# Fifth weight unit earlier at the start; stick-breaking outputs formed already transposed

## What was changed

At the start, the fifth unit's load is issued ahead of the loads of p and the vectors instead of behind them, and VectorE makes its low part ahead of q's rotary products. v's chunk is accumulated in banks 6 and 7 instead of 0 and 1, each of its first halves ahead of the transposes of q's tile; the transposes of p take banks 0 and 1, behind the rotary reads of q. ScalarE copies v between the two copies of k, and TensorE's first scores, in banks 6 and 7, wait for that copy.

In the stick-breaking stage the product with v has v as the stationary side and the transposed weights as the moving side. Head j of a pair lands on partitions 64 j to 64 j + 63, the two heads in turn, so that the output stands transposed in its bank. ScalarE writes its high part from there and VectorE its low part. The copies to xn, the eight transposes of xn for these heads and their two splits of four tiles are gone.

```diff
--- before.py
+++ after.py
@@ -301,6 +301,7 @@
         sinkexp_ready = sem("sinkexp_ready")
         orstd_ready = sem("orstd_ready")
         on_ready = sem("on_ready")
+        sb_hi_ready = sem("sb_hi_ready")
         oT_ready = sem("oT_ready")
         ohi_ready = sem("ohi_ready")
         olo_ready = sem("olo_ready")
@@ -490,7 +491,7 @@
                         u += 1
                         if u == RAW:
                             load_trig()
-                        if u == RAW + 1:
+                        if u == RAW + 2:
                             load_vectors()
                 load(U0["pp0"], rows(ple_w_proj[0], 0, 2, 0, D), 2)
                 load_rows("wo0", diff_w_o[0])
@@ -928,14 +929,14 @@
                 ahead(u + 3)
                 for b in range(2):
                     act.wait_ge(pT_ready, b + 1)
-                    act.activation(phi[:, 2 * b:2 * b + 2, :].rearrange("p a c -> p (a c)"), ps[:, 6 + b, :], ACT.Copy)\
+                    act.activation(phi[:, 2 * b:2 * b + 2, :].rearrange("p a c -> p (a c)"), ps[:, b, :], ACT.Copy)\
                         .then_inc(phi_ready, 1)
                 ahead(u + 4)
                 ahead(u + 5)
-                for t in range(T):
-                    copy_k(slice(0, 4), t)
+                copy_k(slice(0, 4), 0)
                 act.wait_ge(rstd_ready, 2)
-                v_copy(0, "qkv0.2", u + 5, 0)
+                v_copy(0, "qkv0.2", u + 5, 6)
+                copy_k(slice(0, 4), 1)
 
                 def at_copy0(s):
                     copy_T(ATd[:, s % 2].rearrange("p k c -> p (k c)"), ps[:, TB, 0:2 * P])
@@ -1079,6 +1080,11 @@
                     n = 2 * (qt + 1) * P
                     copy_T(ETs[:, 0:n], ps[:, TB, 0:n])
 
+                def sb_hi(s):
+                    pr, qt = SB_BLOCKS[s]
+                    act.wait_ge(o_ready, S_AT["S"] + s + 1)
+                    act.activation(ohi[:, pr, qt * P:(qt + 1) * P], ps[:, OB, 0:P], ACT.Copy).then_inc(sb_hi_ready, 1)
+
                 def dil_exp(s):
                     j, qt = DIL_BLOCKS[s]
                     n = 3 * (qt + 1) * P
@@ -1106,14 +1112,14 @@
                 for n in range(3, 5):
                     ahead(IN2[n][2])
                 for s in range(9):
+                    if s > 1:
+                        sb_hi(s - 2)
                     if s:
                         sb_copy(s - 1)
                     if s < 8:
                         sb_sigmoids(s)
-                    if s == 7:
-                        o_hi(0, 4, 8, 0, False)
                     ahead(IN2[5 + s][2])
-                o_hi(0, 4, 9, 1, False)
+                sb_hi(7)
                 preload(4, ACT.Exp)
                 for s in range(9):
                     if s:
@@ -1121,10 +1127,10 @@
                     if s < 8:
                         dil_exp(s)
                     if s == 7:
-                        o_hi(4, 2, 10, 0, False)
+                        o_hi(4, 2, 8, 0, False)
                     ahead(U0["gl2"] + 1 + s)
                 preload(7, ACT.Sigmoid)
-                o_hi(4, 2, 11, 1, False)
+                o_hi(4, 2, 9, 1, False)
                 act.wait_ge(in2_read, in2_count[-1])
                 gates(gb, 8)
                 gates(ga, 0, range(6))
@@ -1505,16 +1511,16 @@
 
 
                 u = U0["qkv0"]
+                ahead(u + 1)
                 for t in range(T):
                     rope_mul(0, t, "qkv0.0", u + 1, 0, 8)
-                ahead(u + 1)
                 ahead(u + 2)
                 for t in range(T):
                     rope_mul(1, t, "qkv0.1", u + 3, 2, 8)
                 ahead(u + 3)
                 for b in range(2):
                     dve.wait_ge(phi_ready, b + 1)
-                    dve.tensor_tensor(plo[:, 2 * b:2 * b + 2, :].rearrange("p a c -> p (a c)"), ps[:, 6 + b, :],
+                    dve.tensor_tensor(plo[:, 2 * b:2 * b + 2, :].rearrange("p a c -> p (a c)"), ps[:, b, :],
                                       phi[:, 2 * b:2 * b + 2, :].rearrange("p a c -> p (a c)").bitcast(F32), ALU.subtract)\
                         .then_inc(plo_ready, 1)
                 dve.tensor_copy(identb[:, :], ident)
@@ -1677,10 +1683,12 @@
                     pair = lambda v: v[:, 0:2 * nk].rearrange("p (j c) -> p j c", j=2)
                     dve.tensor_tensor(pair(sba), pair(sbp), sbc[:, :, SEQ - nk + 1:SEQ + 1], ALU.mult).then_inc(mix_ready, 1)
 
-                def sb_out(s):
+                def sb_lo(s):
                     pr, qt = SB_BLOCKS[s]
-                    dve.wait_ge(o_ready, S_AT["S"] + s + 1)
-                    dve.tensor_copy(xn[:, qt, 2 * pr * HD:(2 * pr + 2) * HD], ps[:, OB, 0:2 * HD]).then_inc(o_read, 1)
+                    cols = slice(qt * P, (qt + 1) * P)
+                    dve.wait_ge(sb_hi_ready, s + 1)
+                    dve.tensor_tensor(olo[:, pr, cols], ps[:, OB, 0:P], ohi[:, pr, cols].bitcast(F32), ALU.subtract)\
+                        .then_inc(o_read, 1)
 
                 def dil_max(s):
                     j, qt = DIL_BLOCKS[s]
@@ -1716,19 +1724,16 @@
                 for s in range(9):
                     if s < 8:
                         sb_block(s)
-                    if s == 7:
-                        o_lo(0, 4, 8, 0, False)
                     ahead(IN2[5 + s][2])
+                    in2_evac(5 + s)
                     if s:
-                        sb_out(s - 1)
-                    in2_evac(5 + s)
-                o_lo(0, 4, 9, 1, False)
+                        sb_lo(s - 1)
                 for s in range(9):
                     if s < 8:
                         dil_max(s)
                         dil_sum(s)
                     if s == 7:
-                        o_lo(4, 2, 10, 0, False)
+                        o_lo(4, 2, 8, 0, False)
                     if s == 8:
                         dil_out(7)
                     ahead(U0["gl2"] + 1 + s)
@@ -1736,7 +1741,7 @@
                         dil_out(s - 1)
                     if s < 7:
                         in2_evac(in2_at["gl1"] + s)
-                o_lo(4, 2, 11, 1, False)
+                o_lo(4, 2, 9, 1, False)
                 for j in range(4):
                     if j % 2 == 0:
                         dve.wait_ge(weights_used, U0["sbup"] + j // 2 + 1)
@@ -2018,7 +2023,7 @@
                 u = U0["qkv0"]
 
                 def chunk_half(base, c, j, t, xwait=None):
-                    tm_half(base + 2 * c + j, t, xhi, xlo, 4, 2 * (c % 2) + t, j == 0, j == 1,
+                    tm_half(base + 2 * c + j, t, xhi, xlo, 4, (0, 2, 6)[c] + t, j == 0, j == 1,
                             None if xwait is None else xwait + 4 * j, k0=4 * j)
 
                 def chunk_piece(u, j, t, a, bank):
@@ -2069,13 +2074,14 @@
                     for t in range(T):
                         chunk_half(u, 1, j, t)
                 for t in range(T):
+                    chunk_half(u, 2, 0, t)
                     qk_T(0, "0q0", t, flat_tiles(t, 4))
-                    chunk_half(u, 2, 0, t)
                 pe.wait_ge(p_loaded, 32)
+                pe.wait_ge(rope_read, 2)
                 for b in range(2):
                     for k in range(2):
                         for t in range(T):
-                            ins = pe.transpose(ps[:, 6 + b, k * SEQ + t * P:k * SEQ + (t + 1) * P],
+                            ins = pe.transpose(ps[:, b, k * SEQ + t * P:k * SEQ + (t + 1) * P],
                                                pst[:, b, t, k * P:(k + 1) * P], ident)
                     ins.then_inc(pT_ready, 1)
                 pe.wait_ge(vecs_loaded, 16 * 13)
@@ -2144,8 +2150,6 @@
                     c, j, t = halves[n]
                     if n == 0:
                         pe.wait_ge(rope_read, 4)
-                    if n == 4:
-                        pe.wait_ge(v_ready, 2)
                     if n == 8:
                         pe.wait_ge(rope_read, 6)
                     for a in parts:
@@ -2156,6 +2160,7 @@
 
                 qkv_piece(0)
                 pe.wait_ge(t_free, 4)
+                pe.wait_ge(v_ready, 2)
                 first_scores0(0)
                 qkv_piece(1)
                 qkv_piece(2)
@@ -2441,11 +2446,11 @@
                     pr, qt = SB_BLOCKS[s]
                     pe.wait_ge(t_free, T_USE[f"2S{s}"] + 1)
                     pe.wait_ge(o_read, S_AT["S"] + s)
-                    for j in range(2):
-                        c = (2 * pr + j) * HD
-                        for k in range(qt + 1):
+                    for k in range(qt + 1):
+                        for j in range(2):
+                            c = (2 * pr + j) * HD
                             n = j * (qt + 1) + k
-                            ins = mm(ps[:, OB, j * HD:(j + 1) * HD], ETs[:, n * P:(n + 1) * P], vb[:, k, c:c + HD],
+                            ins = mm(ps[j * HD:(j + 1) * HD, OB, 0:P], vb[:, k, c:c + HD], ETs[:, n * P:(n + 1) * P],
                                      k == 0, k == qt)
```

(9 more changed lines are left out.)

## What the kernel has to compute

```python
# layer 0
q, k, v = jnp.split(h @ w_qkv, 3, axis=-1)          # 1024 columns each
q = apply_rope(q.reshape(B, S, 2 * H, d), cos, sin)
k = apply_rope(k.reshape(B, S, 2 * H, d), cos, sin)
...
# last block: 8 stick-breaking heads of 64
z = jnp.einsum('bhqd,bhkd->bhqk', q_blk, kt) * scale
log_one_minus = jnp.where(causal, jax.nn.log_sigmoid(-z), 0.0)
suffix = lax.cumsum(log_one_minus, axis=3, reverse=True) - log_one_minus
a = jnp.where(causal, jnp.exp(jax.nn.log_sigmoid(z) + suffix), 0.0)
o_b = jnp.einsum('bhqk,bhkd->bhqd', a, vt)          # then o_b @ w_up_sb
```

## Where the time went without the edit

| | |
|---|---|
| median of 3 runs | 1058.12 us (1058.0 to 1059.3) |
| the profiled execution: time, span | 1057.66 us, 1055.9 us |
| granted TensorE clock | 0.999 |
| TensorE busy | 1040.9 us, 99% of the span |
| VectorE busy | 770.1 us, 73% |
| ScalarE busy | 610.0 us, 58% |
| TensorE's longest wait for another engine | 2.3 us, one time |

### Its profile

The page is one execution under the profiler, slowest core; times in us unless marked ns, Lnnn a source line. Parts: engine busy times, 40 slices in busy tenths (PEclk is TensorE's granted clock), DMA queues, the critical chain, the costliest instruction groups (busy, mean ns, idle before and its releaser), DMA issues.

```text
span 1055.9 us, 15681 instructions
## 1 busy us (share of the span) xinstructions
PE 1040.9 (99%) x5934; PEld 899.2 (85%) x5934; DVE 770.1 (73%) x1073; ACT 610.0 (58%) x933; POOL 69.8 (7%) x135
## 2 busy tenths in 40 slices
PE   9999999999999999999999999999999999999997
PEld 8788888888888878888888888999999988888886
DVE  6977678988887875569988887866665587655654
ACT  6667766666556747666656656733444565544442
POOL 1000110000000024200000000500000000000000
PEclk9999999999999999999999999999999999999999
DMA  8633345655555432445665545664443355565541
GB/s 313 223 119 120 120 160 166 233 180 184 197 187 181 153 116 82 142 157 181 219 199 172 187 172 188 198 200 124 146 142 131 119 174 185 197 201 196 169 149 40
DMA packets 114639, 177.42 MB, mean 168 GB/s; under 512 B 3419, under 2 KB 85524, under 8 KB 114580
## 3 DMA queue, kind: packets, MB, share of 16 engines
q1 hardware_dynamic: 113316, 173.93, 49.4%
q10 hardware_dynamic: 1264, 2.69, 0.7%
HBM read 175.56 MB, written 1.05 MB: 167 GB/s over the span
## 4 chain that ended last, share of the span: by engine, by line
PE 86%; DVE 7%; ACT 4%; DMA 2%; issue 1%; ACTq 0%; POOLq 0%; POOL 0%; DVEq 0%
PE ps L1841 83%; DVE wlo L1209 3%; DMA raw<-in_diff_w_qkv 2%; PE ps L1949 1%; ACT scr L852 1%; PE ps L2367 1%; ACT whi L659 1%; PE ps L2134 0%; PE ps L1995 0%; DVE h L1267 0%; DVE scr L1370 0%; ACT whi L671 0%; PE ps L2494 0%; DVE scr L1359 0%; DVE scr L1354 0%
## 5 line engine op out<-in xcount | busy, mean ns | idle before, releaser
L1209 DVE TENSOR_TENSOR wlo<-raw,whi 128x2048 fp32r<-128x2048 f32 x148 | 337.7, 2288 | 56.4 <-ACT whi L659 56.2
L1841 PE MATMUL ps<-xs,whi 128*128 128x512 f32 (+1 forms) x1536 | 336.2, 352 | 0.0
L1841 PEld LDWEIGHTS ps<-xs,whi 128*128 128x128 f32 x1536 | 267.4, 189 | 39.6 <-issue 1.4
L659 ACT ACTIVATE whi<-raw 128x2048 fp32r<-128x2048 f32 x148 | 280.9, 1908 | 25.1 <-PE ps L1841 14.9
L1841 PE MATMUL ps<-xs,wlo 128*128 128x256 f32 x1248 | 202.4, 283 | 0.0
L1841 PE MATMUL ps<-whi,xs 128*128 128x512 f32 (+1 forms) x576 | 184.3, 396 | 2.6 <-DVE wlo L1209 2.3
L1841 PEld LDWEIGHTS ps<-xs,wlo 128*128 128x128 f32 x1248 | 175.2, 192 | 2.9
L1841 PEld LDWEIGHTS ps<-whi,xs 128*128 128x128 f32 x576 | 107.0, 189 | 23.5 <-DVE wlo L1209 2.6
L1841 PE MATMUL ps<-whi,ohi 128*128 128x512 f32 x368 | 124.6, 397 | 0.0
L1841 PE MATMUL ps<-whi,olo 128*128 128x512 f32 x368 | 122.2, 390 | 0.0
L1841 PE MATMUL ps<-wlo,ohi 128*128 128x512 f32 x368 | 122.0, 390 | 0.0
(11 more groups left out here) (189 smaller groups left out, 996.9 us busy)
## 6 DMA issues: line engine op xcount, KB each, us to landing
raw<-in_ffn_w_up SPq DMA_DIRECT2D x44, 1024.0 KB, 5.1
raw<-in_w_in SPq DMA_DIRECT2D x23, 1024.0 KB, 5.3
raw<-in_ffn_w_down SPq DMA_DIRECT2D x22, 1024.0 KB, 4.9
raw<-in_w_mlp_in SPq DMA_DIRECT2D x16, 1024.0 KB, 5.4
raw<-in_w_mlp_out SPq DMA_DIRECT2D x16, 1024.0 KB, 4.8
raw<-in_diff_w_qkv SPq DMA_DIRECT2D x11, 1024.0 KB, 5.8
raw<-in_ple_w_gate SPq DMA_DIRECT2D x8, 1024.0 KB, 4.8
raw<-in_swa_w_qkv SPq DMA_DIRECT2D x6, 1024.0 KB, 5.6
```

The lines of the kernel that those rows point to most:

```text
L659: act.activation(whi[:, u % RING, :], raw[:, u % RAW, :], ACT.Copy).then_inc(hi_ready, 1)
L1209: dve.tensor_tensor(wlo[:, u % RING, :], raw[:, u % RAW, :], whi[:, u % RING, :].bitcast(F32), ALU.subtract).then_inc(lo_ready, 1)
L1841: return pe.matmul(o, l, r, start=start, stop=stop, skip_group_check=True)
```

## A guess before measuring

The prediction took TensorE, busy 99% of the span, to bound the kernel almost everywhere. From 1058.1 us it took 0.9 us for the start and 1.1 us for the stick-breaking stage: 1056.1 us, range 1054.2 to 1057.7.

## Timing with the edit

Run time stayed within half a per cent, down by 0.31%.

The changed kernel took 1055.68 us, median of 8 runs (1055.31 to 1056.16), beside 1059.34 us for the kernel before, 8 runs in the same series (1058.0 to 1060.1). The ratio is 0.9969, 95% interval 0.9959 to 0.9978: faster by 0.31%. The profiled execution after took 1055.41 us with a span of 1053.7 us; that of before had 1057.66 us and 1055.9 us. So the two profiles lie 2.25 us apart and the medians 3.66 us. That gap became the main question of the experiments.

A forecast was written before the change was run, and what follows sets the result against it.

The forecast's parts named there:

- The wait for the fifth unit vanishes: At the start, TensorE's 2.34 us wait for VectorE's low part of the fifth unit was expected to go.
- Only 0.9 us of the 2.34 us stays: At the first mixture, TensorE would newly wait some 1.4 us for VectorE, leaving 0.9 us of gain.
- The stick-breaking stage gives 1.1 us: In the stick-breaking stage, transposes and a wait go, the products cost slightly more: net 1.1 us less.
- The transposes and the wait: In the stick-breaking stage, two groups of four transposes (0.8 us) and the 0.5 us wait for the copied output go.
- The products had been charged 0.2 us more: The 24 products with v, moving side grown from 64 to 128 columns: 0.2 us more, less if halves overlap.
- The start of the sum at 1058.1 us: The time of the kernel before from which the forecast subtracted its gains: 1058.1 us.
- 2.34 us as the wait's whole price: TensorE's wait for the fifth unit at the start was counted as 2.34 us, its largest wait.
- The side on which it ended: Chances for the whole kernel: faster by over 0.2% 0.45, within 0.2% 0.49, slower 0.06.
- the way that had been named for it: Over 0.2% faster if VectorE's run shortens with the order, so the whole 2.34 us stays: 1054.7 us.

## Looking back

### Why the prediction was right, and where it was off

The time was forecast as 1056.1 us, with a range of 1054.2 to 1057.7 us; it was 1055.68 us. The forecast fall was 2.0 us. The two medians lie 3.66 us apart, so the sum missed something.

**The main cause.** TensorE's path became shorter at two places, and a fall of its clock went away. The largest piece is the stick-breaking stage, with 1.75 us. At the start the transposes of the first mixture begin 0.91 us earlier, of which 0.72 us are left when the stick-breaking stage begins. At the end of the two profiled runs, both at a mean granted clock of 0.999, the path is 1057.66 - 1055.41 = 2.25 us shorter.

What the medians fell beyond that goes with the clock. In the kernel before TensorE idled about 2 us at 32 us of the span, waiting for the fifth unit. In 17 of its 51 runs with a listed clock the run's mean granted clock was 0.996 or 0.997 instead of 0.998 or 0.999; those runs had a median of 1059.8 us in either of two series, the others 1057.9 and 1058.2 us. No run of the kernel before was profiled at the lower clock, but one with the stick-breaking change alone was: there the granted clock is at 0.50 from 36 to 38 us, right behind the wait, and 4.41 us go into what takes 2.86 us at 1.00. With 16 idle products on zeros put into the wait of the kernel before, which shortens no work, none of 11 runs had the lower clock, and the median fell from 1058.80 to 1057.76 us. Of this fall 0.56 us is what the absence of such runs gives (the runs of before at the higher clock have a median of 1058.24 us in that series), and 0.48 us stays open. None of the changed kernel's 8 runs had the lower clock either. For the 8 runs of before beside them no clock is listed, but five lie at 1059.3 to 1060.1 us and three at 1058.0 to 1058.1 us. If the five are such runs, 1058.07 - 1055.68 = 2.4 us is the path and 1059.34 - 1058.07 = 1.3 us the clock.

**The wait for the fifth unit vanishes:** right. VectorE begins the low part at 28.10 us, and TensorE goes on without waiting for it. With the fifth unit's load issued earlier and nothing else changed the wait stayed, at 1.81 us, and the time was 1057.70 us against 1058.19 us, a difference within the noise. With the start's new order and banks, but the load in its old place, the wait was gone and the kernel took 1057.18 us. The order took the wait away, not the load.

**Only 0.9 us of the 2.34 us stays, because VectorE's reordered work sets the first mixture:** right in size by the traces: the first mixture is ready at 53.17 us, where the forecast had put it at about 53.3, and its transposes start 0.91 us earlier. In the timed runs the change at the start alone took 1057.34 us against 1058.19 us, of which the clock is a part; against the runs of before at the higher clock, 1057.87 us, it is 0.53 us. The place was half wrong. Of 1.49 us of new waiting, 1.18 us come earlier, when TensorE waits for ScalarE's copy of k behind two units' high parts, and only 0.31 us at the mixture, where the forecast had put 1.4 us. That the mixture would hold TensorE up anyway, if the copy came earlier, is read from VectorE's rows (it goes from the low parts into the first maximum at 50.46 us without idling) and was not tried.

**The stick-breaking stage gives 1.1 us:** the mechanism was right, the size too small; it gave 1.75 us in the traces, and with the stage changed alone 1057.87 - 1056.01 = 1.86 us between runs at the higher clock. Two terms were off. The transposes and the wait had been priced at 1.3 us; the stretches that held them shrank by 0.52 us and 1.19 us, 1.7 us. The products had been charged 0.2 us more; they came out about even. (The forecast also took the eight records that it read for eight of the 24 products; they are four, of two records each. Its flat charge did not depend on that.) In the blocks with eight records they take 0.59 us instead of 0.84 us. That goes with quicker loads of the stationary side: eight of 64 columns are busy 0.42 us, eight of 128 columns 1.08 us. The gain is given back at the borders: the gap between the last projection product and the first of the products with v is 0.21 us instead of 0.12 us (757.11 to 757.32, against 758.13 to 758.25), and in the blocks with four records there is little to gain. That the two heads write different column halves in turn does not matter: with one head's products after the other's the kernel took 1055.62 us.

**The start of the sum at 1058.1 us, and 2.34 us as the wait's whole price:** this is the step that failed. The forecast took the wait for idle time alone. The wait also put the clock at risk. The one profile of before does not show that, with a granted clock of 1.00 in the 4 us behind its wait; of the three runs of before then known, one at 1059.3 us lies where the runs at the lower clock lie. So there was luck in how close the forecast came: 1058.1 us is about what the kernel before takes without the loss, and the path shrank by 2.25 to 2.4 us instead of 2.0 us. From the median of all eight runs, 1059.34 us, the same fall of 2.0 us would have given 1057.3 us.

**The side on which it ended:** faster by over 0.2% had been given a chance of 0.45, within 0.2% one of 0.49; with a ratio of 0.9969 (0.9959 to 0.9978) the first came about. It did not come by the way that had been named for it, that VectorE's run shortens and the whole 2.34 us stays: VectorE's first maximum starts only 0.34 us earlier (50.46 against 50.80). It came by the larger gain of the stick-breaking stage and by the clock; the path alone, 2.25 of 1057.66 us, is 0.21%, just over the border.

### What to carry to other kernels

A wait of TensorE has two prices: the idle time on the path, and the clock behind it. Look at the list of clocks and times of all runs, not at one profile; two groups of times with two mean clocks point to a wait that sometimes lets the clock fall, and a few idle products put into it show whether those runs go away. When one wait is taken away, follow the other engines' order to the next joint, since here 1.5 of 2.34 us came back within 20 us; and where an output is transposed only to be used, swapping the product's sides can form it transposed, here at about no cost in product time.

### What the runs showed of the hardware

- A wait of TensorE of 2.00 us, after 21 us of work without a pause, was followed by the 1.2 GHz level in one profiled run (granted clock 0.50 from 36 to 38 us, 0.57 over 35 to 39 us); waits of 2.34 and 1.81 us in two other profiled runs were not (1.00 over 35 to 39 us in both). It differs from run to run: 17 of 51 runs of the kernel before list the lower mean clock. With 0.84 us of idling left in the wait it was 0 of 11. The Trainium skill, "TensorE: Matmul & The Clock Gate", section "What's actually happening", says that a monitor sets the clock by how busy TensorE has been recently, with two levels, and that its view is "free-running", not tied to the kernel's start. The 0.50 and 1.00 here agree with two levels, and the run-to-run chance fits the second; no run here looks into the monitor itself.
- Sixteen idle products of 128 columns on zeros took 1.06 us, 0.05 us each behind the first; in the kernel's first 5 us, thirty of them took 3.38 us, 0.11 us each. The granted clock is listed at 1.00 in both stretches, so why they differ stays open.
- Going from a stationary side of 128 columns to one of 64 cost TensorE about 0.09 us more than a change of operands at the same width (0.21 against 0.12 us, from the last projection product to the first product with v).
